# Four projection units instead of three run over the normalised tiles, with the sums of squares in another bank

## What was changed

The first four units of the up projection now run over the tiles (`ahead_four`). Units 0 and 1 make all their passes there, units 2 and 3 those of their high weights only, unit 3 three tiles behind; the passes of the low weights of units 2 and 3 (`weights_low`) come after the sums of squares, with the spread of the roots between them. Unit 0 goes to bank 4, which held the sums; the sums go to the bank of unit 4, whose `bank_free` TensorE passes before the tiles. The second round, units 4 to 7, is taken out of the loop. On ScalarE the high half of unit 3's weights is copied in two pieces in the turns of tiles 1 and 2 (before: whole, in the turn of tile 5), and that of unit 4 before the root. On VectorE the low half of unit 2's weights moves from between tiles 0 and 1 to behind the tiles, followed by those of units 3 and 4, all before the reciprocal.

```diff
+    fixed.update({(f"up{l}", 0): 4 for l in range(2)})
...
+        def sums_bank(stage):
+            return gbank(gid(f"up{stage[-1]}", 4)) if stage.startswith("ffnpre") else bank[4]
...
+            def ahead_four(us, gs, rh, rl, hi_wait, lo_wait, lag, summed=None):
+                out = [gbank(gi)[:, 0:T] for gi in gs]
+                def high(n, k):
+                    mmul(out[n], wh[:, us[n] % R, k * P:(k + 1) * P], rh[:, k, :], start=k == 0, stop=False)
+                def low(n, k):
+                    m = mmul(out[n], wh[:, us[n] % R, k * P:(k + 1) * P], rl[:, k, :], start=False, stop=n < 2 and k == 7)
+                    if n < 2 and k == 7:
+                        m.then_inc(unit_used, 1)
+                for k in range(8):
+                    hi_wait(k)
+                    if summed and 2 <= k < DIRECT + 2:
+                        pe.wait_ge(sem("sq"), 8 * NORMS[summed] + k - 1)
+                        tile_sums(summed, k - 2, k == 2)
+                    for n in range(2):
+                        if k == 0:
+                            bank_free(pe, gs[n])
+                            pe.wait_ge(lo_ready, us[n] + 1)
+                        high(n, k)
+                        mmul(out[n], wl[:, us[n] % R, k * P:(k + 1) * P], rh[:, k, :], start=False, stop=False)
+                    if k == 0:
+                        bank_free(pe, gs[2])
+                        pe.wait_ge(hi_ready, us[2] + 1)
+                    high(2, k)
+                    lo_wait(k)
+                    for n in range(3):
+                        low(n, k)
+                    if k >= lag:
+                        if k == lag:
+                            bank_free(pe, gs[3])
+                            pe.wait_ge(hi_ready, us[3] + 1)
+                        high(3, k - lag)
+                        low(3, k - lag)
+                for k in range(8 - lag, 8):
+                    high(3, k)
+                    low(3, k)
+            def weights_low(u, gi, rh):
+                pe.wait_ge(lo_ready, u + 1)
+                for k in range(8):
+                    m = mmul(gbank(gi)[:, 0:T], wl[:, u % R, k * P:(k + 1) * P], rh[:, k, :], start=False, stop=k == 7)
+                m.then_inc(unit_used, 1)
...
-                ahead(range(u0, u0 + AHEAD), range(g0, g0 + AHEAD), hH, hL,
-                      *prenorm_waits(f"ffnpre{l}"), summed=f"ffnpre{l}")
+                bank_free(pe, g0 + 4)
+                ahead_four(range(u0, u0 + 4), range(g0, g0 + 4), hH, hL, *prenorm_waits(f"ffnpre{l}"), lag=3, summed=f"ffnpre{l}")
                 stats(f"ffnpre{l}")
-                bank_free(pe, g0 + 3)
-                unit(u0 + 3, gbank(g0 + 3)[:, 0:T], hH, hL, hook=rms_at(f"ffnpre{l}", 5))
-                with pe.Fori(1, FT // 2) as it:
+                weights_low(u0 + 2, g0 + 2, hH)
+                spread_rms(f"ffnpre{l}")
+                weights_low(u0 + 3, g0 + 3, hH)
+                for s in range(4, 8):
+                    bank_free(pe, g0 + s)
+                    unit(u0 + s, gbank(g0 + s)[:, 0:T], hH, hL)
+                with pe.Fori(2, FT // 2) as it:
...
+            def hi_half(u, half):
+                c = slice(512 * half, 512 * half + 512)
+                if half == 0:
+                    act.wait_ge(raw_landed[u % R], 16 * (u // R + 1))
+                    act.wait_ge(unit_used, u - R + 1)
+                ins = A(wh[:, u % R, c], raw[:, u % R, c], ACT.Copy)
+                if half:
+                    ins.then_inc(hi_ready, 1)
...
                     if l == 1 and j in (2, 3):
                         ple_copy(j - 2)
-                    if j == 5:
-                        hi(UNITS[f"ple_a{l}"] + R)
                     x_added(act, f"mixpost{l}", j)
                     prenorm(l, j, 80)
+                    if j in (1, 2):
+                        hi_half(UNITS[f"ple_a{l}"] + R, j - 1)
...
+                        hi(u0 + R)
                         root(f"ffnpre{l}")
-                        hi(u0 + R)
...
-                postnorm(f"mixpost{l}", lambda j: prenorm_lo(f"ffnpre{l}", l, j, 80), 1, {1: UNITS[f"out{l}"] + 7 + R, 8: UNITS[f"ple_a{l}"] + R})
+                postnorm(f"mixpost{l}", lambda j: prenorm_lo(f"ffnpre{l}", l, j, 80), 1, {8: UNITS[f"up{l}"] + 2})
+                lo(UNITS[f"up{l}"] + 3)
+                lo(UNITS[f"up{l}"] + R)
                 inverse_root(f"ffnpre{l}")
-                lo(UNITS[f"up{l}"] + R)
```

More of the change, by code:

```diff
@@ L644, in ahead @@
                         pe.wait_ge(sem("sq"), 8 * NORMS[summed] + k - 1)
-                        tile_sums(k - 2, k == 2)
+                        tile_sums(summed, k - 2, k == 2)
                     for u, gi in zip(us, gs):
@@ L658, in prenorm_waits, with tile_sums @@
+            def weights_low(u, gi, rh):
[3 more added lines that the diff above has]
+                m.then_inc(unit_used, 1)
             def prenorm_waits(stage):
                 return [lambda k: pe.wait_ge(sem("h_hi"), eights(stage, k)), lambda k: pe.wait_ge(sem("h_lo"), eights(stage, k))]
-            def tile_sums(j, first, last=False):
+            def tile_sums(stage, j, first, last=False):
@@ L663, in tile_sums @@
                 for t, c in enumerate((0, P, T - P)):
-                    m = mmul(bank[4][:, t:t + 1], sqb[:, j, c:c + P], ones[:, 0:1], start=first and t == 0, stop=last, skip_group_check=True)
+                    m = mmul(sums_bank(stage)[:, t:t + 1], sqb[:, j, c:c + P], ones[:, 0:1], start=first and t == 0, stop=last, skip_group_check=True)
                 if last:
@@ L671, in stats @@
                 pe.wait_ge(sem("sq_added"), added(stage, len(ADDED[stage])))
-                tile_sums(base, base == 0, stage in WHOLE)
+                tile_sums(stage, base, base == 0, stage in WHOLE)
                 if stage not in WHOLE:
                     pe.wait_ge(sem("sq"), 8 * NORMS[stage] + KT)
-                    tile_sums(KT - 1, False, True)
+                    tile_sums(stage, KT - 1, False, True)
             def spread_rms(stage):
@@ L1050, in _ @@
                 u0, g0 = UNITS[f"up{l}"], gid(f"up{l}", 0)
-                ahead(range(u0, u0 + AHEAD), range(g0, g0 + AHEAD), hH, hL,
-                      *prenorm_waits(f"ffnpre{l}"), summed=f"ffnpre{l}")
+                bank_free(pe, g0 + 4)
+                ahead_four(range(u0, u0 + 4), range(g0, g0 + 4), hH, hL, *prenorm_waits(f"ffnpre{l}"), lag=3, summed=f"ffnpre{l}")
                 stats(f"ffnpre{l}")
-                bank_free(pe, g0 + 3)
-                unit(u0 + 3, gbank(g0 + 3)[:, 0:T], hH, hL, hook=rms_at(f"ffnpre{l}", 5))
-                with pe.Fori(1, FT // 2) as it:
+                weights_low(u0 + 2, g0 + 2, hH)
[5 more added lines that the diff above has]
+                with pe.Fori(2, FT // 2) as it:
                     for s in range(4):
-                        gi = g0 + s
+                        gi = g0 + 4 + s
                         pe.wait_ge(sem(("us" if s % 2 else "gp") + str(l)), it * 2 + (s // 2 - 1))
@@ L1099, in hi @@
                 A(wh[:, u % R, :], raw[:, u % R, :], ACT.Copy).then_inc(hi_ready, 1)
+            def hi_half(u, half):
[6 more added lines that the diff above has]
+                    ins.then_inc(hi_ready, 1)
             def root(stage):
                 act.wait_ge(sem("sq_sum"), NORMS[stage] + 1)
-                A(ms[:], bank[4][:, 0:3], ACT.Sqrt, scale=1.0 / D, bias=cst[:, 5:6]).then_inc(sem("root"), 1)
+                A(ms[:], sums_bank(stage)[:, 0:3], ACT.Sqrt, scale=1.0 / D, bias=cst[:, 5:6]).then_inc(sem("root"), 1)
             def table(function):
@@ L1799, in ffn_round @@
                         ga, gu = g0 + 2 * s, g0 + 2 * s + 1
+                        gate_bank, up_bank = [gbank(g + (0 if first else 4)) for g in (ga, gu)]
                         hist = NC[:, l, 0:64].rearrange("p (r j) -> p r j", r=2)[:, :, bass.ds(j, 1)].rearrange("p r j -> p (r j)")
@@ L1803, in ffn_round @@
                         bank_full(dve, ga, it * 4)
-                        V.tensor_tensor(gp[:, s, 2:258], gbank(ga)[:, 0:TP], rstd[:, 0:TP], ALU.mult)
-                        V.tensor_tensor(gp[:, s, 260:324], gbank(ga)[:, TP:T], rstd[:, TP:T], ALU.mult).then_inc(sem(f"gp{l}"), 1)
+                        V.tensor_tensor(gp[:, s, 2:258], gate_bank[:, 0:TP], rstd[:, 0:TP], ALU.mult)
+                        V.tensor_tensor(gp[:, s, 260:324], gate_bank[:, TP:T], rstd[:, TP:T], ALU.mult).then_inc(sem(f"gp{l}"), 1)
                         if first and s == 0:
@@ L1817, in ffn_round @@
                         bank_full(dve, gu, it * 4)
-                        V.tensor_tensor(us[:, s, :], gbank(gu)[:, 0:T], rstd[:], ALU.mult).then_inc(sem(f"us{l}"), 1)
+                        V.tensor_tensor(us[:, s, :], up_bank[:, 0:T], rstd[:], ALU.mult).then_inc(sem(f"us{l}"), 1)
                         if s or not first:
```

## The computation

```python
x = x + rmsnorm(mix, prm['ln_mix_post'][i])
f, cs = conv_ffn(rmsnorm(x, prm['ln_ffn_pre'][i]), ...)

def conv_ffn(h, w_up, conv_w, conv_b, w_down, conv_state):
    g, u = jnp.split(h @ w_up, 2, axis=-1)
    ...
    y = (jax.nn.gelu(gc) * u) @ w_down
```

## Where the time went without the edit

| | before |
|---|---|
| median of 3 runs | 1045.9 us (1045.81 to 1046.08) |
| the profiled execution's own time | 1045.78 us |
| its span | 1044.0 us |
| PE busy | 1035.6 us (99%) |
| DVE busy | 663.3 us (64%) |
| ACT busy | 543.9 us (52%) |
| chain that ended last | PE 98%, DVE 2% |
| granted TensorE clock, mean | 0.999 |

### Its profile

The page is one execution under the profiler, slowest core; times in us unless marked ns, Lnnn a source line. Parts: engine busy times, 40 slices in busy tenths (PEclk is TensorE's granted clock), DMA queues, the critical chain, the costliest instruction groups (busy, mean ns, idle before and its releaser), DMA issues.

```text
span 1044.0 us, 19860 instructions
## 1 busy us (share of the span) xinstructions
PE 1035.6 (99%) x7150; PEld 1020.4 (98%) x7150; DVE 663.3 (64%) x1201; ACT 543.9 (52%) x928; POOL 203.2 (19%) x321
## 2 busy tenths in 40 slices
PE   9999999999999999999999999999999999999998
PEld 8989999999999999999999999999999999999998
DVE  6886477777767743335976665777777777433356
ACT  7675565555555543335756545655555545433353
POOL 3211222222232210002200002222232332100000
PEclk9999999999999999999999999999999999999999
DMA  8433324444444444444434326264444444444432
GB/s 319 143 109 110 124 85 161 161 161 158 143 143 158 142 151 154 152 150 142 142 126 157 102 103 160 82 162 161 161 161 143 154 145 153 151 141 162 141 121 72
DMA packets 43188, 150.53 MB, mean 144 GB/s; under 512 B 5200, under 2 KB 6880, under 8 KB 43136
## 3 DMA queue, kind: packets, MB, share of 16 engines
q1 hardware_dynamic: 41792, 146.31, 43.1%
q0 software_dynamic: 1200, 3.36, 0.9%
q10 hardware_dynamic: 144, 0.13, 0.0%
HBM read 145.68 MB, written 4.14 MB: 144 GB/s over the span
## 4 chain that ended last, share of the span: by engine, by line
PE 98%; DVE 2%; ACT 0%; issue 0%; POOL 0%; POOLq 0%; DVEq 0%
PE bank L624 28%; PE bank L625 28%; PE bank L626 28%; PE bank L651 3%; PE bank L654 1%; PE bank L987 1%; PE bank L664 1%; PE bank L889 1%; PE bank L850 1%; PE bank L690 1%; PE bank L866 1%; DVE hL L1419 0%; DVE xT L1441 0%; PE bank L1028 0%; PE bank L1030 0%; PE bank L1029 0%
## 5 line engine op out<-in xcount | busy, mean ns | idle before, releaser
L1415 DVE TENSOR_TENSOR wl<-raw,wh 128x1024 fp32r<-128x1024 f32 x270 | 334.4, 1239 | 245.5 <-ACT wh L1099 244.1
L624 PE MATMUL bank<-hH,wh 128*128 128x320 f32 x1280 | 399.3, 312 | 0.6 <-DVE kT L1455 0.5
L626 PE MATMUL bank<-hH,wl 128*128 128x320 f32 x1280 | 395.5, 309 | 0.0
L625 PE MATMUL bank<-hL,wh 128*128 128x320 f32 x1280 | 395.5, 309 | 0.0
L1099 ACT ACTIVATE wh<-raw 128x1024 fp32r<-128x1024 f32 x270 | 284.5, 1055 | 154.4 <-PE bank L626 148.6
L624 PEld LDWEIGHTS bank<-hH,wh 128*128 128x128 f32 x1280 | 240.4, 188 | 1.6 <-DVE kT L1455 0.7
L625 PEld LDWEIGHTS bank<-hL,wh 128*128 128x128 f32 x1280 | 240.4, 188 | 0.2
L626 PEld LDWEIGHTS bank<-hH,wl 128*128 128x128 f32 x1280 | 240.3, 188 | 0.0
L624 PE MATMUL bank<-hidden_hi,wh 128*128 128x320 f32 x720 | 223.2, 310 | 0.5 <-ACT mix L1300 0.5
L626 PE MATMUL bank<-hidden_hi,wl 128*128 128x320 f32 x720 | 222.5, 309 | 0.0
L625 PE MATMUL bank<-hidden_lo,wh 128*128 128x320 f32 x720 | 222.5, 309 | 0.0
(11 more groups left out here) (302 smaller groups left out, 937.7 us busy)
## 6 DMA issues: line engine op xcount, KB each, us to landing
raw<-in_weights SPq DMA_DIRECT2D x270, 512.0 KB, 3.3
xT<-in_x SPq DMA_DIRECT2D x4, 320.0 KB, 5.4
out_y<-xT SPq DMA_DIRECT2D x8, 160.0 KB, 1.8
pef<-in_p SPq DMA_DIRECT2D x1, 640.0 KB, 5.0
out_fox_k<-kT POOLq DMA_DIRECT2D x1, 640.0 KB, 3.3
C<-in_state POOLq DMA_DIRECT2D x1, 514.0 KB, 3.6
kcT<-in_fox_k SPq DMA_DIRECT2D x1, 512.0 KB
vcache<-in_fox_v SPq DMA_DIRECT2D x1, 512.0 KB
```

The lines of the kernel that those rows point to most:

```text
L624: mmul(out, a, rh[:, k, :], start=first, stop=False)
L625: mmul(out, a, rl[:, k, :], start=False, stop=False)
L626: m = mmul(out, b, rh[:, k, :], start=False, stop=last)
L1415: V.tensor_tensor(wl[:, u % R, :], raw[:, u % R, :], wh[:, u % R, :].bitcast(F32), ALU.subtract).then_inc(lo_ready, 1)
```

## On the chip

The kernel needs nearly the same time, 0.38% more.

The changed kernel takes 1049.36 us, the median of 14 runs (1047.84 to 1054.26); the kernel before, beside it, 1046.0 us (1045.72 to 1046.46). The ratio is 1.0038 (95% interval 1.003 to 1.0046): slower by 3.4 us, and with a spread that the kernel before does not have. The profiled execution took 1049.4 us, with a span of 1047.6 us against 1044.0.

The account below looks back on a forecast made before the run. The prediction took the kernel as bounded by TensorE, busy 99% of the span. Its terms, -1.1 (layer 0) - 0.15 (loop seam) + 3.0 (stall) = +1.75 us, gave 1047.6 us, range 1046.4 to 1049.4.

Parts of the forecast that it names:

- The gain in layer 0: At the eight tiles of layer 0, low halves come about 1.2 us sooner and TensorE waits less: 1.1 us gained.
- the unrolled round: In layer 1, taking the second round out of the loop saves one loop turn's seam, about 0.15 us.
- The stall in layer 1: Before the first tile pass TensorE waits for ScalarE's copy out of the sums' bank, free near 668.3: about 3.0 us.
- within 0.2%: Verdict for the whole kernel: time within 0.2% of the kernel before, chance 0.50.
- slower: Verdict for the whole kernel: slower than the kernel before by over 0.2%, chance 0.43.
- The named way to slower: Layer 0's gain is eaten by waiting for the reciprocal roots behind three weight splits (3 x 1.22 us), ending at 1048.9 us.

Follow-up runs that it names:

- run 13: Not a run number: the text reads "in the profiled run 13 passes", meaning thirteen passes in the profiled execution of the changed kernel, which took 1049.4 us.

## Looking back

### Why the prediction was half right

**The main cause.** In layer 1 TensorE stands still for 2.9 us, since its first pass over the tiles now waits for the bank of the sums, and ScalarE empties that bank late: its copy stands behind two half copies of weights, the first of which waits for TensorE's last embedding pass. Behind that stall the granted clock falls to 0.50, the level of 1.2 GHz, which costs another 1.5 us in the profiled run; in nine of the 14 runs the mean clock is 0.998 or less. With the gain of 1.0 us in layer 0 this makes -1.0 + 2.9 + 1.5 = 3.4 us of the 3.6 us by which the profiled span grew; the medians differ by 3.4 us. Put into the kernel before with nothing else of the change, such a stall of about 3 us took it from 1045.84 to 1050.56 us. With the copies put ahead of the half copies the changed kernel took 1046.85 us. With one small store left out as well, which had kept a second wait of this layer alive, it took 1044.67 us against 1045.89 us of the kernel before: the rest of the change is a gain of 1.2 us.

**The gain in layer 0: right.** 1.1 us was forecast, from the low halves of the tiles coming 1.2 us sooner. Measured: they come 1.0 us sooner, layer 0 is over 1.0 us earlier in the profile, and the kernel with neither wait is 1.2 us faster. In layer 0 unit 4 starts 1.2 us earlier, of which some 0.2 us is given back as unit 7 waits for its weight split. The 0.15 us that the unrolled round was to save in layer 1 did not appear: the kernel with neither wait is 1.2 us ahead at the start of layer 1 and no further ahead at the end. Whether the moved split alone gives the gain, or the greater number of passes per tile has a part in it, no run separates.

**The stall in layer 1: right in place, mechanism and size.** 3.0 us was forecast, for the wait for the sums' bank, which ScalarE empties behind the two half copies; the next pass came 3.07 us after the last embedding pass, where it had come 0.14 us after it, so 2.9 us.

**The step that failed: the sum ended with the stall.** It was -1.1 (layer 0) - 0.15 (the unrolled round) + 3.0 (the stall), or 1047.6 us. The fastest run took 1047.84 us; so far the sum is right. But a stall of 3 us was priced as 3 us: the term for a lower clock behind it was missing. In the profiled run 13 passes behind it started 0.27 us apart, at the granted clock 0.50, and the stall cost 2.9 + 1.5 = 4.4 us. The runs show how often: three of 14 lie within 0.1 us of 1047.84, two are at 1048.25 and 1048.85, five between 1049.3 and 1049.5 with a mean clock of 0.998, three near 1052.5 with 0.995, and the slowest, 1054.26, with 0.994. So the median came out 1.8 us above the forecast, at the edge of its range, and not "within 0.2%" came, which had been given the largest chance, but "slower", by 0.38%. In the kernel before TensorE waits 0.76 us at most once the work is under way, and its granted clock is 1.00 in every 4 us of the span, so the price could not be read there; but the stall was known to be new, and the upper part of the range and the chance of slower should have been given more.

**The named way to slower: wrong.** It was the wait for the reciprocal roots, behind three weight splits. In the trace of layer 0 the spread of the roots starts at 158.09, right as the eight passes ahead of it end, without a wait, and the 1048.9 us were passed by another way.

**What the prediction did not see.** The same move of unit 2's split behind the tiles, which brings the low halves sooner in layer 0, delays in layer 1 the load of unit 6, which needs the buffer, by 12 to 14 us, into the time of a store of 2 KB in pieces of 4 bytes. Behind that store the load takes 13.7 us to land in place of 3.2 us where the bank's stall is removed, and unit 6 then waits 2.7 us. With the store left out this load landed in 6.0 us and nothing waited. The Trainium skill ("DMA: Bandwidth & Descriptors", Specifications) puts the smallest transfer at full rate at 512 bytes; the runs agree in direction, as from 680 to 684 us of the changed kernel's span the DMA engines are as good as fully busy (1.13 in the row) while they move only 40 GB/s, against a mean of 144 over the whole kernel; by what mechanism, no run here shows.

```profile
680.00:684.00 4.00, 4.00 (x31) 3.99 (x30) 1.32 (x2) 2.31 (x3) 0.00 (x0) 1.00 1.13 40
```

In the full change the bank's stall covers this wait: with the split early again and the stall left in place the fastest run was 1047.61 us, against 1047.84. That is why taking away the stall alone gave 1046.85 and not 1044.7 us, and why halving it (1.4 us) brought up 1.5 us of the other: the two waits are in a row, and only the later end counts. With every store kept, the copies first and unit 2's split put back early, the kernel took 1045.67 us, no different from the kernel before (ratio 0.9999).

**What stays open.** What decides whether the clock falls behind such a wait: behind 2.7 to 2.8 us it fell in two profiles and held in two others. Behind the stall put into the kernel before it fell in all five runs, by their times and mean clocks. Runs of 1052 us and more came only in the full change (four of 14) and in the full change with unit 2's split put back between the tiles (one of 10). Whether the runs near 1052.5 us have one long stretch at the lower clock or several was not profiled.

### What to carry to other kernels

When a group moves to another bank, look up who reads that bank's last tenant, and where that read stands in its engine's queue: a half copy ahead of it that waits for TensorE turns a free bank into a stall. Price a new stall of TensorE of some 3 us at its length plus a stretch at half clock behind it, and widen the range upward. When one wait is removed, ask which later one it was covering: here a split moved behind the tiles had delayed a load into a store, and it showed only when the first wait was gone.

### What the runs showed of the hardware that was not expected

One wait of 2.8 us of TensorE is enough for the granted clock to fall to 0.50 for some 3.4 us (13 passes at 0.27 us), and the same wait may pass at 1.00 in another run. Waits of 1.4 and 1.5 us in one profile left it at 1.00. A store of 2 KB in 4-byte pieces takes 9.6 to 12.0 us to land, and 512 KB loads issued while it is under way land after up to 14.2 us in place of 3.2 us; without the store the longest took 6.1 us.
